# A hybrid attention and delta-rule layer on eight cores: the recurrence begun ten steps sooner, empty-state products left out, keys turned ahead of queries, the last merge in quarters, modulation weights loaded first

## The chip, the cores and the metric

The kernel runs on the eight cores of one Trainium2 chip. Each core computes 128 of the 1024 rows of the output and shares nothing with the others while it runs. The metric is the device time of the slowest core in microseconds (us). Each core has TensorE (PE in the rows: matrix products; PEld is its weight load), VectorE (DVE), ScalarE (ACT), GpSimd (POOL, unused here) and SyncE (SP), whose queue issues all transfers (DMA) in this kernel. An engine works through its own list of instructions in order; between engines only semaphores order the work.

## What is computed

One layer, cut to what matters here:

```python
mod = silu(c) @ ada_w + ada_b;  shift, scale, gate = split(mod, 3)
h = rms_norm(x, norm_g) * (1 + scale) + shift
p = h @ w_in      # q, k, v, z of attention; q, k, v, z, b, a of the delta rule; two merge gates
# (A) stick-breaking attention, 8 heads x 64, over all earlier keys
o_sb = stick_breaking_attention(rms_norm(q), rms_norm(k), v) * silu(z)
# (B) gated delta rule, 4 heads x 128, chunk by chunk:
#     S_t = a_t (I - b_t k_t k_t^T) S_{t-1} + b_t k_t v_t^T,  o_t = S_t^T q_t / sqrt(Dk),  S_0 = 0
o_dn = rms_norm(gated_delta_rule(l2(conv q), l2(conv k), conv v, beta, g)) * silu(z_dn)
y = sigmoid(merge_sb) * (o_sb @ w_branch_sb) + sigmoid(merge_dn) * (o_dn @ w_branch_dn)
out = x + gate * (y @ w_out)
```

## The kernel before

Each core gets x so shifted that its own 128 rows are the last tile of eight (tile 7, `OWN`), with zeros in front. It computes keys and values of all eight tiles for both branches, queries and everything behind them for its own tile only. Products that need accuracy are done in three passes on parts of float32 (a high half and a rest): `three`, lines 241 to 245. A `place` gives each tensor a fixed address, and many share one, so a load often has to wait until an earlier tensor is done with.

The order of everything is written out by hand, per engine, in three stages.

**Start** (`pe_start`, `act_start`, `dve_start`, `sp_start`). SyncE loads in `LOAD_ORDER`: tiles of x (x0 to x7, 512 KB), modulation weights (a0 to a7, 1 MB), key weights (w0 to w3). For each of eight column blocks kt, TensorE forms a row of modulation products (`modulation_rows`, line 353), ScalarE copies it (line 436), TensorE turns it into a column (`modulation`, line 362), ScalarE makes shift and gain and scales the key weights. ScalarE also takes the high half of each x tile (line 426) and its squares. The key products (`key_part`) run in seven parts per kt, and the modulation of kt+1 is put between them.

**Middle** (`pe_middle` and its like). TensorE works through `NZ` = 192 steps z (a step is the three passes of one kt of a key or value unit, lines 243 to 245) and then 16 pieces of own products (`own_part`, line 1779: o=0 and o=1, the own queries, eight pieces each). Tables of step numbers say after which step something else is put in: `VALUE_AT` (value rows turned by TensorE and scaled by VectorE, line 1137, the last at step 100), `KV_HI_AT` and `KV_LO_AT` (split of the next weights, lines 699 and 704), `AT_NORM` and `AT_RSQRT` (squares of the second half of the attention keys on ScalarE, line 771; sums on VectorE, line 777; root on ScalarE, lines 782 and 783; Newton steps and scaling on VectorE, lines 235 to 239 and 794). At step `AT_LEVEL` the inverses of the 32-blocks are joined (`below_32`, line 1192, which waits for all eight value scalings, because they free its bank), then come 12 steps of joining, and at `AT_SCAN` the recurrence over the eight tiles begins. For tile r it does, each with steps z between (`CUTS`): keys times state (`from_state`, line 1285; 1290 for the own queries), right side (VectorE, line 1298), product with the inverse (`solved`, line 1307), new values (line 1313), their product with the keys (`to_state`, line 1321), new state (line 1327). The state starts as zeros (line 608).

**End** (`pe_end` and its like). The own queries are normed (VectorE, to line 1833), turned and split; the keys, 1024 per pair of heads, are turned (`flip_keys`, line 251) and split; then for eight heads scores, a scan on VectorE, turns of the weights and products with the values (`values`, line 1969, which wait for `vrows`), with the own products o=2 to o=13 between. At the end the branch products (`branch_first`, `branch_last`, lines 2045 and 2053), the merge (`merge_sb`, lines 2084 and 2085), its turning (`flip_merged`), the output product (line 2111) and the gated residual (line 2119).

SyncE's queue in this stretch: two own weights (slots 2, 3), the keys `krows`, then own weight 4, which goes into the buffer of o=0 and so waits for its last piece (`own_mm` 1); behind it in the same queue 6, 7, 5, a store of values, 8 to 11, and then the two loads of `vrows` (lines 2146 and 2148).

Of the kernel before, what the change touches and what calls it, by code (L numbers as in the profile page):

```python
# [16 lines left out]
ALU = mybir.AluOpType  # L17
# [3 lines left out]
P = 128  # L21
# [16 lines left out]
def hybrid_block(nc, xT, xown, cols, ada1, adag, adab, rows_in, w1, wdn, wkv, wba, wown, const, real, out):  # L38
# [18 lines left out]
    with ctx:  # L57
# [192 lines left out]
        def turn_r(out_, in_):  # L250
# [29 lines left out]
        SUM_AT = {(4, 2): 0, (4, 5): 1, (5, 0): 2, (5, 2): 3}  # L280
        LOAD_ORDER = ("x0", "a0", "w0", "x1", "a1", "w1", "x2", "a2", "x3", "a3", "w2", "x4", "x5", "a4", "x6", "x7", "a5",
                      "w3", "a6", "kv", "a7")
# [108 lines left out]
        def pe_start(pe):  # L391
# [5 lines left out]
            for kt in range(KT - 1):  # L397
                have_parts(pe, kt)
                for i, u in enumerate(EARLY):
                    if (kt, i) in SUM_AT:  # L400
                        sum_quarter(pe, SUM_AT[kt, i])
                    if i == 1:
                        modulation_rows(pe, kt + 1)
                    if i == 3:
                        modulation(pe, kt + 1)
                    key_part(u, kt)
# [119 lines left out]
        def dve_start(dve):  # L526
# [80 lines left out]
            nc.vector.tensor_copy(identr[:], ident[:])  # L607
            nc.vector.memset(state[:], 0.0)
            low_x(0)
# [668 lines left out]
        def from_state(pe, r):  # L1278
            if r >= 1:
                pe.wait_ge(g["S"], r)  # L1280
            else:
                pe.wait_ge(g["va"], ST)
                pe.wait_ge(gate_row, GATE_ROW)
            for h in range(DNH):
                t = nc.tensor.matmul(bank(0)[:, P * h:P * h + P], dnT[:, h, P * r:P * r + P], state[:, h, :], start=True, stop=True)  # L1285
            t.then_inc(g["KS"], 1)
            if r == OWN:
                pe.wait_ge(own_ok, 1)
                for h in range(DNH):
                    t = nc.tensor.matmul(bank(1)[:, P * h:P * h + P], dnq[:, h, :], state[:, h, :], start=True, stop=True)  # L1290
                t.then_inc(g["QS"], 1)

        def right_side(dve, r):
            dve.wait_ge(g["KS"], r + 1)
            if r >= 1:
                dve.wait_ge(g["Y"], r)
            for h in range(DNH):
# [26 lines left out]
        def new_state(dve, r):  # L1324
            dve.wait_ge(g["SU"], r + 1)
            for h in range(DNH):
                t = nc.vector.scalar_tensor_tensor(out=state[:, h, :], in0=state[:, h, :], scalar=dec4[:, 2, r, h:h + 1],
# [62 lines left out]
        KV_LO_AT = {54: 2, 88: 3}  # L1390
        AT_PARTS, AT_GATE, AT_FINISH, AT_QUERY, AT_NORM, AT_RSQRT = 56, 60, 50, 66, 101, 107
        AT_LEVEL, LEVEL = 114, 12
        AT_SCAN = AT_LEVEL + LEVEL


        CUTS = [(2, 1, 2, 1, 3) if r % 2 == 0 else (4, 1, 3, 2, 3) for r in range(OWN - 1)] + [(4, 1, 3, 1, 1), (2, 1, 1, 1, 1)]
        assert AT_SCAN + sum(sum(c) for c in CUTS) == NZ + 2 * KT

# [39 lines left out]
        def pe_middle(pe):  # L1438
# [52 lines left out]
            for r in range(ST):  # L1491
                places = scan_cuts(r)
                ahead = r // 2 + 1 if r % 2 == 0 and r + 2 < ST else None
                from_state(pe, r)
                z(*places[0])
# [18 lines left out]
        def act_middle(act):  # L1514
# [44 lines left out]
            def z(a, b):  # L1559
                for n in range(a, b):  # L1560
# [12 lines left out]
                    if n == AT_QUERY:  # L1573
                        squares_q(act)
                        act.preload_act_table_set("natural_log_exp_and_others")
                        rsqrt_q(act)
                    if n in (90, AT_NORM + 1):
                        square_keys(act, 1, int(n > 90))
                    if n == AT_RSQRT:
# [488 lines left out]
        def branch_last(pe):  # L2068
            for j in range(2):
                branch_high(pe, j, 2)  # L2070
            for j in range(2):
                branch_low(pe, j, 2).then_inc(sb_mm, 1)
# [6 lines left out]

        def merge_sb(dve, j):  # L2080

            two = slice(2 * CHUNK * j, 2 * CHUNK * (j + 1))
            dve.wait_ge(sb_mm, j + 1)
            link(dve, dve_chain, nc.vector.tensor_tensor(y[:, 0, two], b_bank(j, 0), merges[:, 0, two], ALU.mult))
            nc.vector.tensor_tensor(y[:, 0, two], y[:, 0, two], y[:, 1, two], ALU.add).then_inc(y_ok2, 1)

# [3 lines left out]
        def flip_merged(pe, j):  # L2090
            pe.wait_ge(y_ok2, j + 1)
            for n in (2 * j, 2 * j + 1):
                for k in range(2):
                    at = CHUNK * n + P * k
# [69 lines left out]

        def pe_end(pe):
            flip_queries(pe, 0)
            for pair in range(PAIRS - 1):
                flip_keys(pe, pair)
# [36 lines left out]

        def act_end(act):
            high_queries(act, 0)
            for n in range(2 * PAIRS - 2):
                high_keys(act, n)
# [36 lines left out]
        def dve_end(dve):  # L2246
            low_queries(dve, 0)

            for i in range(2):
                nc.vector.memset(stick[i][:, S:S + 1], 1.0)  # L2250
            for n in range(2 * PAIRS - 2):
                low_keys(dve, n)
            scan(dve, 0)
            for n in range(2 * PAIRS - 2, 2 * PAIRS):
# [32 lines left out]
            low_gated(dve, 2)  # L2287
            for j in range(NM // 2):
                merge_sb(dve, j)
            dve.wait_ge(gate_in, 16)  # L2290
# [92 lines left out]
```

## Time and profile before

| | |
|---|---|
| median of three runs | 420.61 us (419.91 to 420.80) |
| the profiled execution | 419.19 us |
| its span, from first to last instruction, on the slowest core (core 2) | 417.3 us |
| spans of the eight cores | 411.9 to 417.3 us |
| mean granted clock of the cores | 0.986 to 1.000 |
| busy on core 2: TensorE, VectorE, ScalarE | 392.5, 269.0, 188.7 us |
| mean transfer rate over the span | 158 GB/s |

All rows are of core 2 unless they name another. Times in rows count from the span's first instruction. A timeline row reads: start, duration, engine, line, operation, out<-in, form, count, and in square brackets how long the engine had been idle and what ended that. "issue" there means that the profile shows no releaser. SPq rows are issues of transfers. The granted clock is a share of TensorE's 2.4 GHz: 1.00 or 0.50 (1.2 GHz), and shares between are means over a stretch.

### The profile page before, as it was taken

What the parts mean: (1) busy time and instruction counts of PE and PEld (TensorE: products, weight loads), DVE (VectorE), ACT (ScalarE), POOL (GpSimd) and SP (SyncE); (2) the same over time, 40 slices, a digit from 0 to 9 for tenths busy, and PEclk for the clock granted to TensorE, in tenths of its full rate; (3) what the DMA queues carried; (4) which work ended last, traced back from release to release, by engine and by line L of the source; (5) the groups of instructions that cost most, each with busy time, mean ns of one, the idle gap of its engine ahead of it and who ended that gap; (6) DMA issues with size and microseconds to landing.
All of it is one profiled execution on the core that took longest, in us unless ns stands there. A gap on an engine that the chain in (4) does not pass through costs nothing.

```text
span 417.3 us, 7402 instructions; the slowest of 8 cores (411.9 to 417.3 us)
## 1 busy us (share of the span) xinstructions
PE 392.5 (94%) x3060; PEld 340.9 (82%) x3060; DVE 269.0 (64%) x468; ACT 188.7 (45%) x369; POOL 0.2 (0%) x4
## 2 busy tenths in 40 slices
PE   5788999999999999999999999999998999998987
PEld 5566767899898889888899989999977887877865
DVE  2348659999695888999845724334445984777232
ACT  3347566569687875314133431212116572565010
POOL 0000000000000000000000000000000000000000
PEclk9999999999999999999999999999998999999999
DMA  7999950040230308754363109028069999918201
GB/s 180 294 308 322 305 142 2 6 146 2 101 103 0 103 0 275 229 201 153 141 166 62 76 29 287 20 101 291 15 193 358 281 333 300 344 25 262 122 0 50
DMA packets 27412, 66.03 MB, mean 158 GB/s; under 512 B 15730, under 2 KB 17778, under 8 KB 21876
## 3 DMA queue, kind: packets, MB, share of 16 engines
q1 hardware_dynamic: 27380, 65.57, 49.8%
q8 instruction: 24, 0.39, 0.4%
q14 instruction: 8, 0.07, 0.1%
HBM read 57.70 MB, written 7.87 MB: 157 GB/s over the span
## 4 chain that ended last, share of the span: by engine, by line
PE 80%; DMA 9%; DVE 4%; ACT 4%; issue 1%; SPq 1%; ACTq 0%
PE psum L243 14%; PE psum L244 13%; PE psum L245 13%; PE psum L1779 12%; DMA xt<-xT 8%; PE psum L251 4%; PE psum L2111 3%; PE psum L2045 2%; PE psum L1285 2%; PE psum L1307 2%; PE psum L1321 2%; DMA adagb<-adag 2%; PE psum L1904 2%; PE psum L1969 1%; PE psum L1078 1%
## 5 line engine op out<-in xcount | busy, mean ns | idle before, releaser
L243 PE MATMUL psum<-kv_hi,hhi 128*128 128x256 f32 (+1 forms) x256 | 76.8, 300 | 0.5 <-issue 0.5
L244 PE MATMUL psum<-kv_lo,hhi 128*128 128x256 f32 (+1 forms) x256 | 72.3, 282 | 0.0
L245 PE MATMUL psum<-kv_hi,hlo 128*128 128x256 f32 (+1 forms) x256 | 72.3, 282 | 0.0
L1779 PE MATMUL psum<-own_w,hown 128*128 128x256 f32 x224 | 53.4, 390 | 1.1 <-ACT merges L1799 1.1
L243 PEld LDWEIGHTS psum<-kv_hi,hhi 128*128 128x128 f32 x256 | 48.5, 190 | 3.9 <-issue 3.3
L1779 PEld LDWEIGHTS psum<-own_w,hown 128*128 128x128 f32 x224 | 42.2, 195 | 8.6 <-issue 3.3
L244 PEld LDWEIGHTS psum<-kv_lo,hhi 128*128 128x128 f32 x256 | 48.7, 190 | 0.0
L245 PEld LDWEIGHTS psum<-kv_hi,hlo 128*128 128x128 f32 x256 | 48.5, 190 | 0.0
L243 PE MATMUL psum<-hhi,w3hi 128*128 128x512 f32 (+1 forms) x96 | 35.2, 366 | 0.3 <-issue 0.3
L245 PE MATMUL psum<-hhi,w3lo 128*128 128x512 f32 (+1 forms) x96 | 34.1, 355 | 0.0
L244 PE MATMUL psum<-hlo,w3hi 128*128 128x512 f32 (+1 forms) x96 | 34.0, 354 | 0.0
L865 DVE SCALAR_TENSOR_TENSOR cacc<-dnT,par,cacc 128x1023 f32<-128x1023 f32 (+2 forms) x24 | 30.8, 1282 | 0.7
L1927 DVE TENSOR_TENSOR_SCAN stick<-stick,floor 128x1024 f32<-128x1024 f32 x8 | 18.3, 2290 | 16.9 <-ACT stick L1915 16.9
L243 PE MATMUL psum<-hhi,w1hi 128*128 128x512 f32 x64 | 27.5, 429 | 0.5 <-issue 0.5
L245 PE MATMUL psum<-hhi,w1lo 128*128 128x512 f32 x64 | 25.1, 392 | 0.0
L244 PE MATMUL psum<-hlo,w1hi 128*128 128x512 f32 x64 | 25.1, 391 | 0.0
L243 PEld LDWEIGHTS psum<-hhi,w3hi 128*128 128x128 f32 x96 | 18.1, 189 | 3.1 <-issue 0.7
L245 PEld LDWEIGHTS psum<-hhi,w3lo 128*128 128x128 f32 x96 | 18.1, 189 | 2.6
L244 PEld LDWEIGHTS psum<-hlo,w3hi 128*128 128x128 f32 x96 | 18.2, 189 | 2.4
L745 ACT ACTIVATE rowbuf<-psum,mask 128x256 f32<-128x256 f32 x16 | 7.5, 471 | 27.1 <-PE psum L245 27.1
L747 ACT COPY rowbuf<-psum 128x256 f32<-128x256 f32 x16 | 5.9, 377 | 24.9 <-PE psum L245 24.9
L243 PEld LDWEIGHTS psum<-hhi,w1hi 128*128 128x128 f32 x64 | 12.0, 188 | 5.9 <-issue 4.0
(273 smaller groups left out, 741.4 us busy)
## 6 DMA issues: line engine op xcount, KB each, us to landing
own_w<-wown SPq DMA_DIRECT2D x22, 1024.0 KB, 12.2
ada<-ada SPq DMA_DIRECT2D x8, 1024.0 KB, 14.3
xt<-xT SPq DMA_DIRECT2D x8, 512.0 KB, 12.5
kv_raw<-wkv SPq DMA_DIRECT2D x4, 1024.0 KB, 6.0
w3raw<-wdn SPq DMA_DIRECT2D x8, 512.0 KB, 4.9
adagb<-adag SPq DMA_DIRECT2D x8, 512.0 KB, 4.6
kv_scratch<-rowbuf SPq DMA_DIRECT2D x4, 1024.0 KB, 8.1
m_scratch<-inv SPq DMA_DIRECT2D x2, 1024.0 KB, 5.5
```

Of the source, the lines that this page charges most:

```text
L243: nc.tensor.matmul(out_, lh, rh, start=first, stop=False, skip_group_check=True)
L244: nc.tensor.matmul(out_, lh, rl, start=False, stop=False, skip_group_check=True)
L245: return nc.tensor.matmul(out_, ll, rh, start=False, stop=last, skip_group_check=True)
L251: return nc.tensor.transpose(out_.bitcast(F32R), in_, identr[:, :])
L865: f = nc.vector.scalar_tensor_tensor(out=acc[:, j:], in0=raw[:, 0:S - j], scalar=tap(DNH + t, TAPS - 1 - j), in1=acc[:, j:], op0=ALU.mult, ...
L1285: t = nc.tensor.matmul(bank(0)[:, P * h:P * h + P], dnT[:, h, P * r:P * r + P], state[:, h, :], start=True, stop=True)
L1307: t = nc.tensor.matmul(bank(6)[:, P * h:P * h + P], inv[:, DNH * r + h, :], rhs[:, h, :], start=True, stop=True)
L1321: t = nc.tensor.matmul(bank(7)[:, P * h:P * h + P], kr[:, r % 2, h, :], xs[:, h, :], start=True, stop=True)
L1779: t = nc.tensor.matmul(own_cols(o), hown[:, kt, :], own_w[slot(o)][:, kt, :], start=kt == 0, stop=kt == KT - 1, skip_group_check=True)
L1904: t = nc.tensor.matmul(bank(2 * i + half), qT[part, a, pair, :], kT[part, b, pair, 512 * half:512 * half + 512], start=a == b, stop=a == 1 ...
L1927: nc.vector.tensor_tensor_scan(s_, s_, floor[:][:, ::-1], 1.0, ALU.mult, ALU.max).then_inc(scan_ok, 1)
L2111: t = nc.tensor.matmul(f_cols(n), yT[:, kt, :], own_w[slot(F0 + n)][:, kt, :], start=kt == 0, stop=kt == KT - 1, skip_group_check=True)
```

## The change

Five edits, none of which changes what is computed.

1. The weights a0 are loaded ahead of x0, and in the second column block (kt = 1) the row product for kt = 2 stands after three key parts instead of one, its column product after five instead of three.
2. `AT_LEVEL` goes from 114 to 104, `AT_NORM` and `AT_RSQRT` from 101 and 107 to 92 and 98, the first squares from step 90 to 82. `VALUE_AT` stays. The last two entries of `CUTS` take the ten steps: 18 and 8 pieces where 10 and 6 stood.
3. For tile 0 there is no product with the state; the right side and the new state are copies, and the state is not zeroed.
4. The keys of the first pair are turned and split ahead of the queries.
5. In `branch_last` the rest products of the first half stand ahead of the second half's, and `merge_sb` and `flip_merged` go by quarters of 256 columns.

```diff
-        LOAD_ORDER = ("x0", "a0", "w0", "x1", "a1", "w1", "x2", "a2", "x3", "a3", "w2", "x4", "x5", "a4", "x6", "x7", "a5",
+        LOAD_ORDER = ("a0", "x0", "w0", "x1", "a1", "w1", "x2", "a2", "x3", "a3", "w2", "x4", "x5", "a4", "x6", "x7", "a5",
...
-                    if i == 1:
+                    if i == (3 if kt == 1 else 1):
                         modulation_rows(pe, kt + 1)
-                    if i == 3:
+                    if i == (5 if kt == 1 else 3):
                         modulation(pe, kt + 1)
...
         def right_side(dve, r):
-            dve.wait_ge(g["KS"], r + 1)
-            if r >= 1:
-                dve.wait_ge(g["Y"], r)
+            if r == 0:
+
+                dve.wait_ge(g["va"], ST)
+                nc.vector.tensor_copy(rhs[:], dnT[:, DNH:CT, 0:P]).then_inc(g["R"], 1)
+                return
+            dve.wait_ge(g["KS"], r)
+            dve.wait_ge(g["Y"], r)
...
             dve.wait_ge(g["SU"], r + 1)
+            if r == 0:
+                nc.vector.tensor_copy(state[:], by_head(bank(7))).then_inc(g["S"], 1)
+                return
...
-        AT_PARTS, AT_GATE, AT_FINISH, AT_QUERY, AT_NORM, AT_RSQRT = 56, 60, 50, 66, 101, 107
-        AT_LEVEL, LEVEL = 114, 12
+        AT_PARTS, AT_GATE, AT_FINISH, AT_QUERY, AT_NORM, AT_RSQRT = 56, 60, 50, 66, 92, 98
+        AT_LEVEL, LEVEL = 104, 12
...
-        CUTS = [(2, 1, 2, 1, 3) if r % 2 == 0 else (4, 1, 3, 2, 3) for r in range(OWN - 1)] + [(4, 1, 3, 1, 1), (2, 1, 1, 1, 1)]
+        CUTS = [(2, 1, 2, 1, 3) if r % 2 == 0 else (4, 1, 3, 2, 3) for r in range(OWN - 1)] + [(5, 3, 4, 3, 3), (2, 2, 2, 1, 1)]
...
-                from_state(pe, r)
+                if r:
+                    from_state(pe, r)
...
-                    if n in (90, AT_NORM + 1):
-                        square_keys(act, 1, int(n > 90))
+                    if n in (82, AT_NORM + 1):
+                        square_keys(act, 1, int(n > 82))
...
             for j in range(2):
                 branch_high(pe, j, 2)
-            for j in range(2):
                 branch_low(pe, j, 2).then_inc(sb_mm, 1)
...
+        def merge_sb(dve, n):
+
+            j, i = n // 2, n % 2
+            cols_ = slice(CHUNK * n, CHUNK * (n + 1))
             dve.wait_ge(sb_mm, j + 1)
...
+            link(dve, dve_chain, nc.vector.tensor_tensor(y[:, 0, cols_], b_bank(j, 0)[:, CHUNK * i:CHUNK * (i + 1)],
+                                                         merges[:, 0, cols_], ALU.mult))
+            nc.vector.tensor_tensor(y[:, 0, cols_], y[:, 0, cols_], y[:, 1, cols_], ALU.add).then_inc(y_ok2, 1)
...
-            pe.wait_ge(y_ok2, j + 1)
             for n in (2 * j, 2 * j + 1):
+                pe.wait_ge(y_ok2, n + 1)
...
         def pe_end(pe):
+            flip_keys(pe, 0)
             flip_queries(pe, 0)
-            for pair in range(PAIRS - 1):
+            for pair in range(1, PAIRS - 1):
                 flip_keys(pe, pair)
```

ScalarE's and VectorE's lists in the end stage follow the new order of keys and queries.

VectorE's list before, from the value scalings (`dnT`) over the split of the last weights (`kv_lo`), the sums of squares (`ss`), the Newton steps (`nt`, `rstd`) and the key scaling (`rowbuf`) to the join of the 32-blocks (`inv`):

```order
L1137 TENSOR_TENSOR dnT<-psum,c_127 128x4x128 x4
L704 TENSOR_TENSOR kv_lo_160<-kv_raw_156,kv_hi_152 128x2048
L1137 TENSOR_TENSOR dnT<-psum,c_127 128x4x128 x4
L777 TENSOR_REDUCE ss_117<-sqb 128x16 x2
L235 TENSOR_SCALAR nt_120<-ss_117 128x32
L236 TENSOR_TENSOR nt_120<-y_118 128x32
L237 TENSOR_TENSOR nt_120<-nt_120 128x32
L238 TENSOR_SCALAR nt_120<-nt_120 128x32
L239 TENSOR_TENSOR rstd_119<-y_118,nt_120 128x32
L794 TENSOR_TENSOR rowbuf<-rowbuf,rstd_119 128x1024 x2
L1215 COPY inv<-psum 32x16x32 x4
```

The same place now (lines shifted by one):

```order
L703 TENSOR_TENSOR kv_lo_160<-kv_raw_156,kv_hi_152 128x2048
L1136 TENSOR_TENSOR dnT<-psum,c_127 128x4x128
L776 TENSOR_REDUCE ss_117<-sqb 128x16
L1136 TENSOR_TENSOR dnT<-psum,c_127 128x4x128
L776 TENSOR_REDUCE ss_117<-sqb 128x16
L1136 TENSOR_TENSOR dnT<-psum,c_127 128x4x128
L235 TENSOR_SCALAR nt_120<-ss_117 128x32
L236 TENSOR_TENSOR nt_120<-y_118 128x32
L237 TENSOR_TENSOR nt_120<-nt_120 128x32
L238 TENSOR_SCALAR nt_120<-nt_120 128x32
L239 TENSOR_TENSOR rstd_119<-y_118,nt_120 128x32
L793 TENSOR_TENSOR rowbuf<-rowbuf,rstd_119 128x1024 x2
```

The sums of squares now stand between the last value scalings, and the very last of these (`L1136`, the row behind this piece) stands behind the key scaling.

TensorE's list before, from the product of the state with the keys of tile 6 to the output product of tile 7 (`own_w_174` is o=0, `own_w_175` o=1):

```order
L1285 MATMUL psum<-state,dnT 128x128 x4
L1779 MATMUL psum<-own_w_174,hown 128x256 x5
L1307 MATMUL psum<-rhs,inv 128x128 x4
L1779 MATMUL psum<-own_w_174,hown 128x256 x3
L1321 MATMUL psum<-xs,kr 128x128 x4
L1779 MATMUL psum<-own_w_175,hown 128x256 x2
L1285 MATMUL psum<-state,dnT 128x128 x4
L1290 MATMUL psum<-state,dnq 128x128 x4
L1779 MATMUL psum<-own_w_175,hown 128x256 x3
L1307 MATMUL psum<-rhs,inv 128x128 x4
L1779 MATMUL psum<-own_w_175,hown 128x256
L1341 MATMUL psum<-xr,AT 128x128 x4
```

The same place now, from the last pieces before the state product of tile 6 on, and on to the turned keys and queries:

```order
L1784 MATMUL psum<-own_w_174,hown 128x256 x2
L1322 MATMUL psum<-xs,kr 128x128 x4
L1784 MATMUL psum<-own_w_174,hown 128x256 x6
L1282 MATMUL psum<-state,dnT 128x128 x4
L1287 MATMUL psum<-state,dnq 128x128 x4
L1784 MATMUL psum<-own_w_175,hown 128x256 x4
L1308 MATMUL psum<-rhs,inv 128x128 x4
L1784 MATMUL psum<-own_w_175,hown 128x256 x2
L1345 MATMUL psum<-xr,AT 128x128 x4
L1784 MATMUL psum<-own_w_175,hown 128x256 x2
L251 MATMUL psum<-identr,krowsr 128x128 x8
L251 MATMUL psum<-identr,qrowr 128x128 x2
```

Ten steps z stand in the last two tiles now, so o=0 is completed behind the state product of tile 6 (`L1322`), not ahead of it; and eight turns of keys stand ahead of the two of queries.

## Rows read from the trace of the kernel before

**Rows 1.** page, part 1: busy us, share of the span, instructions

```profile
PE 392.5 (94%) x3060; PEld 340.9 (82%) x3060; DVE 269.0 (64%) x468; ACT 188.7 (45%) x369; POOL 0.2 (0%) x4
```

**Rows 2.** timeline, start stage, TensorE and ScalarE

```profile
27.32 1.07 PE L353 MATMUL psum<-ada,silu_c 128*32 128x256 f32 x16 [2.00 <-DMA ada<-ada]
...
35.27 1.05 ACT L426 CAST hhi<-xt 128x1024 fp32r<-128x1024 f32 x1 [1.70 <-DMA xt<-xT]
...
37.59 0.60 PE L362 MATMUL psum<-share,mrow 128*128 128x1 f32 x4 [1.12 <-ACT mrow L436]
```

**Rows 3.** core 5's timeline, and its windows (engines, then PEclk, DMA share, GB/s)

```profile
28.32 1.12 PE L353 MATMUL psum<-ada,silu_c 128*32 128x256 f32 x16 [3.13 <-DMA ada<-ada]
...
30.00:32.60 2.60, 2.60 (x10) 2.12 (x8) 0.00 (x0) 0.00 (x0) 0.00 (x0) 0.50 1.00 348
```

**Rows 4.** timeline, ScalarE and VectorE, 219 to 237 us

```profile
219.13 1.89 ACT L699 CAST kv_hi<-kv_raw 128x2048 fp32r<-128x2048 f32 x1
...
221.83 2.28 DVE L704 TENSOR_TENSOR kv_lo<-kv_raw,kv_hi 128x2048 fp32r<-128x2048 f32 x1
...
228.93 0.69 DVE L1137 TENSOR_TENSOR dnT<-psum,c 128x512 f32<-128x512 f32 x1 [1.10 <-PE psum L251]
...
230.82 1.06 ACT L771 ACTIVATE sqb<-rowbuf 128x1024 f32<-128x1024 f32 x1 [3.87 <-DVE ss L777]
...
231.91 1.22 DVE L777 TENSOR_REDUCE ss<-sqb 128x16 f32<-128x1024 f32 x1 [1.17 <-ACT sqb L771]
...
233.78 0.18 DVE L235 TENSOR_SCALAR nt<-ss 128x32 f32<-128x32 f32 x1 [0.65 <-ACT y L783]
...
234.90 2.36 DVE L794 TENSOR_TENSOR rowbuf<-rowbuf,rstd 128x1024 f32<-128x1024 f32 x2
```

**Rows 5.** timeline, TensorE, last value rows and products of the 32-blocks

```profile
228.43 0.46 PE L251 MATMUL psum<-identr,dnTr 128*128 128x128 f32 x4
...
233.55 2.21 PE L1192 MATMUL psum<-X,inv 32*32 32x32 f32 x128
```

**Rows 6.** chain of work (start, us, what), and timeline, TensorE, recurrence

```profile
246.91 0.89 PE psum L1285 x8
...
303.78 0.91 PE psum L1321 x8
...
305.88 1.16 PE L1285 MATMUL psum<-state,dnT 128*128 128x128 f32 x8 [0.35 <-DVE state L1327]
```

**Rows 7.** SyncE's timeline; vrows' landing; window; TensorE on cores 2 and 0

```profile
303.81 9.48 SPq L1753 DMA_DIRECT2D own_w<-wown  x4
...
328.10 0.33 SPq L2146 DMA_DIRECT2D vrows<-kv_scratch  x1
...
DMA to landing us min/median/max: 13.8/14.9/15.9
...
323.00:342.00 19.00, 18.69 (x102) 15.95 (x101) 16.73 (x26) 13.56 (x34) 0.00 (x0) 1.00 1.00 301
...
342.00 1.97 PE L1969 MATMUL psum<-wT,vrows 128*64 128x128 f32 x32 [0.32 <-issue]
...
340.64 1.97 PE L1969 MATMUL psum<-wT,vrows 128*64 128x128 f32 x32 [1.59 <-issue]
```

**Rows 8.** timeline, TensorE, queries' turn and own pieces, cores 2 and 0

```profile
314.64 0.36 PE L251 MATMUL psum<-identr,qrowr 128*128 128x128 f32 x2 [1.71 <-DVE qrow L1833]
...
317.16 3.26 PE L1779 MATMUL psum<-own_w,hown 128*128 128x256 f32 x8
...
315.81 1.96 PE L1779 MATMUL psum<-own_w,hown 128*128 128x256 f32 x8
```

**Rows 9.** timeline, VectorE and TensorE, the last merge

```profile
397.48 0.69 DVE L2084 TENSOR_TENSOR y<-psum,merges 128x512 f32<-128x512 f32 x1 [4.41 <-PE psum L2053]
...
398.95 0.54 PE L251 MATMUL psum<-identr,yr 128*128 128x128 f32 x4 [1.28 <-DVE y L2085]
...
405.79 0.42 DVE L2119 TENSOR_TENSOR res<-psum,gate 128x256 f32<-128x256 f32 x1 [5.57 <-PE psum L2111]
```

More of the change, by code:

```diff
@@ L607, in dve_start @@
             nc.vector.tensor_copy(identr[:], ident[:])
-            nc.vector.memset(state[:], 0.0)
             low_x(0)
@@ L1278, in from_state @@
         def from_state(pe, r):
-            if r >= 1:
-                pe.wait_ge(g["S"], r)
-            else:
-                pe.wait_ge(g["va"], ST)
+            pe.wait_ge(g["S"], r)
+            if r == 1:
                 pe.wait_ge(gate_row, GATE_ROW)
@@ L1293, in right_side @@
         def right_side(dve, r):
-            dve.wait_ge(g["KS"], r + 1)
-            if r >= 1:
-                dve.wait_ge(g["Y"], r)
+            if r == 0:
[4 more added lines that the diff above has]
+            dve.wait_ge(g["Y"], r)
             for h in range(DNH):
@@ L2078, in merge_dn @@
             nc.vector.tensor_tensor(y[:, 1, two], b_bank(j, 1), merges[:, 1, two], ALU.mult).then_inc(dn_ok, 1)
-        def merge_sb(dve, j):
-            two = slice(2 * CHUNK * j, 2 * CHUNK * (j + 1))
+        def merge_sb(dve, n):
+            j, i = n // 2, n % 2
+            cols_ = slice(CHUNK * n, CHUNK * (n + 1))
             dve.wait_ge(sb_mm, j + 1)
-            link(dve, dve_chain, nc.vector.tensor_tensor(y[:, 0, two], b_bank(j, 0), merges[:, 0, two], ALU.mult))
-            nc.vector.tensor_tensor(y[:, 0, two], y[:, 0, two], y[:, 1, two], ALU.add).then_inc(y_ok2, 1)
+            link(dve, dve_chain, nc.vector.tensor_tensor(y[:, 0, cols_], b_bank(j, 0)[:, CHUNK * i:CHUNK * (i + 1)],
+                                                         merges[:, 0, cols_], ALU.mult))
+            nc.vector.tensor_tensor(y[:, 0, cols_], y[:, 0, cols_], y[:, 1, cols_], ALU.add).then_inc(y_ok2, 1)
         def y_cols(n):
@@ L2206, in act_end @@
         def act_end(act):
+            high_keys(act, 0)
+            high_keys(act, 1)
             high_queries(act, 0)
-            for n in range(2 * PAIRS - 2):
+            for n in range(2, 2 * PAIRS - 2):
                 high_keys(act, n)
@@ L2246, in dve_end @@
         def dve_end(dve):
-            low_queries(dve, 0)
-            for i in range(2):
-                nc.vector.memset(stick[i][:, S:S + 1], 1.0)
             for n in range(2 * PAIRS - 2):
                 low_keys(dve, n)
+                if n == 1:
+                    low_queries(dve, 0)
+                    for i in range(2):
+                        nc.vector.memset(stick[i][:, S:S + 1], 1.0)
             scan(dve, 0)
@@ L2287, in dve_end @@
             low_gated(dve, 2)
-            for j in range(NM // 2):
-                merge_sb(dve, j)
+            for n in range(NM):
+                merge_sb(dve, n)
             dve.wait_ge(gate_in, 16)
```

## The prediction

> **What bounds the kernel now.** I read the page first: TensorE is busy for 94% of the span [rows 1], so an edit gains only where it takes products away or fills one of TensorE's few waits. Then the waits of TensorE with their releasers, then the timeline around each place that the change touches, and last the transfers, because two of the waits are ended by one. Three places matter.
>
> In the start, on core 2 (the slowest), TensorE waits 2.00 us for modulation weights before the third row product, and later 1.12 us at the next column product for ScalarE, which has itself just waited for a tile of x at 35.27 us [rows 2]. So whatever is won ahead of that tile is waited away at 37.59.
>
> In the middle, VectorE, which is idle most of the time, is busy around 220 to 237 us with a chain that is serial with ScalarE: split of the last weights, values, sums of key squares, root, scaling of keys [rows 4]. TensorE does not feel it, because its products of the 32-blocks come 5 us after the last value rows [rows 5].
>
> At the end of the recurrence a train of 1 MB loads begins: the first is issued at 303.81, when the first own product (o=0) frees its buffer, and from then on the queue never runs dry (DMA share 1.00 from 323 to 342). The values vrows, issued at 328.10, land 13.8 us later, at 341.9, and TensorE starts the products of the first pair at 342.00 after a wait; core 0 waits 1.59 us there [rows 7]. From the end of o=0 to the landing it is 38.1 us, and that is transfer time, not TensorE's.
>
> **The change part by part.** The sum is made against the profiled execution (span 417.3 us, time 419.19) and then laid on the median of 420.61; the difference of 1.4 us between those two is spread of executions.
>
> Load order, and two pieces of the second key tile ahead of its row product. The weights of the first tile land sooner, x0 later by the time of 1 MB (3.5 us at the 301 GB/s of rows 7); the bytes ahead of every later tile are the same, x4's among them. The two pieces fill most of the 2.00 us wait, but x4 still comes at 35.27, and the column product after it still at 37.59 [rows 2]. I count 0; bounds: +0.5 (ScalarE's first cast in front of the first row copy) and -1.5 (a core that, like core 5, waited 3.13 us and then ran at a granted clock of 0.50 [rows 3]).
>
> Recurrence ten steps sooner. The table of due times moves, but the scaling of values keeps its times, the last at step 100. Key scaling comes to step 100 too and stands ahead of it in VectorE's queue; so does each sum of squares ahead of a value scaling. The products of the 32-blocks wait for the eighth value scaling. Working VectorE's queue through with the durations of rows 4: the squares moved to step 82 push ScalarE's split of the last weights from 221.0 to 222.1; then 2.28 (low half) to 224.3, 0.69 (values) to 224.9, 1.2 (sum) to 226.1, 1.06 (squares on ScalarE) to 227.2, 1.22 (sum) to 228.4. The root costs 0.65 until VectorE goes on, the Newton steps and both scalings take 233.78 to 237.26, 3.5 us: 232.6. Then the last values, 0.69: 233.3. Before, the products began at 233.55, with 13 steps between the last value rows and them, 0.37 us each [rows 5]; ten fewer would let them begin at 229.85. They begin at 233.3: TensorE loses 3.45 us here, and the ten steps are still to be done. Bounds: 0 (if the values were in time) and 4.
>
> No products with the empty state: 0.89 us of TensorE at 246.91 go [rows 6], whole, since it waits for nothing there; on VectorE four operations become one copy, and the cover is the steps between.
>
> The last two steps refilled with 26 instead of 16 pieces. It fills two short waits of the last step (the one at 305.88 is 0.35 us [rows 6], its like stands before the output product: 0.7 together). But o=0 now ends after the state product that it preceded before: 0.91 us [rows 6] pass first. The load train starts at 303.78 + 3.45 - 0.89 + 0.91 = 307.25. The 38.1 us of transfers stay, so vrows land at 345.4 and the first pair's products begin then: +3.4 us on core 2, +3.2 to +3.4 on core 0.
>
> Keys ahead of queries. TensorE waits 1.71 us for the normed queries [rows 8]; eight key turns now fill about 0.8 of it. On core 2 the granted clock fell behind that wait, and the eight own pieces took 3.26 us, on core 0 without the fall 1.96 [rows 8]: 1.3 us more. Both gains lie ahead of vrows, so they count 0: without them TensorE would come to the first pair at about 341 to 342, and it waits until 345.4, some 4 us.
>
> Clock. Four us of waiting is more than the 3.13 us behind which core 5 fell to 0.50 [rows 3]; the 2.6 us left of the stall at the 32-blocks is more than the 1.71 us behind which core 2 fell. Each fall costs about 1.3 us [rows 8], nothing to 1.7 by how far it lies under the wait. I count both, because the slowest of eight cores counts: +2.6. Waits of 2.00 us [rows 2] passed without a fall, so the lower bound is 0.
>
> Last merge in quarters. Before, the first half of the branch product is done at 397.4, VectorE takes 0.69 + 0.69 us, and TensorE waits 1.28 us to 398.95 [rows 9]. Now it is done two products earlier, estimated at 0.4 us, since one of the eight own passes of half their width takes 0.245 [rows 8], and a quarter takes 2 x 0.42 [rows 9] where a half took 1.38: the first turn can start 0.9 earlier, the output product, which needs two quarters turned and copied, 0.8. The last quarter comes 0.1 later than the second half did, but TensorE reaches it later still. -0.8; bounds -1.2 and +0.2. The rows give 0.69 us for 512 columns and 0.42 for 256, so some 0.15 us are paid per instruction. The Trainium skill (VectorE: DVE Perf Modes, the section on the TRN2 errata) has that as a rule, a fixed extra latency per instruction, and it speaks against quarters: four more instructions, 0.6 us. By it, if the last quarter decided, this term would be +0.1 and the sum 426.5; by the rows it is the first quarter that TensorE stands for.
>
> Sum: 3.4 + 2.6 - 0.8 = +5.2 us. 419.19 + 5.2 = 424.4 for a profiled execution, 420.61 + 5.2 = 425.8 against the median. That both falls strike the slowest core in full is not certain; I take 425.6.
>
> **Rivals.**
> The values come in time: if VectorE had worked its queue off by 229.85, because the links of its chain overlap more than I let them, TensorE would lose nothing there. The load train then starts at 303.78 - 0.89 + 0.91, as before; vrows land as before; what is left is the merge: 419.8. For it: VectorE's 1.1 us gaps between the value scalings [rows 4]. Against: the chain of sum, squares, sum, root, scaling is serial, and every link has its row. It decides below some 1 us of lateness.
>
> Faster, by TensorE's work alone: if vrows didn't bind, all of TensorE's gains would count: -0.89 - 0.7 - 0.8 - 1.3 - 0.8 = -4.5, 416.1 without the stall. The place is the first pair's products; it holds if vrows land before TensorE arrives. Against: core 0's 1.59 us there [rows 7].
>
> The stall comes, but the train does not bind (its transfers closing up by 3 us): 3.45 - 0.89 - 0.7 - 0.8 - 0.8 = +0.3, 420.9. Against: DMA share 1.00.
>
> **How the numbers follow.** The stall with the late vrows: 0.80, its own range 422.5 (no fall of the clock) to 428. The values in time: 0.09, around 419.8. Faster by TensorE's work: 0.05. The stall without the train: 0.06, about 420.9. What a measurement of this kernel can tell from no change is 0.2%, 0.84 us: under 419.77 is faster, above 421.45 slower. Faster: the 0.05, and two thirds of the 0.09: 0.11. Same: the rest of it and most of the 0.06: 0.09. Slower 0.80. The range leaves out the fast rivals' lower part and the top of the first: 419.8 to 427.8.
>
> **What would show it.** The products of the 32-blocks wait some 2.5 us on VectorE's dnT; if they wait less than 1, the first step fails. The first own load after the recurrence is issued near 307 on core 2; the products of the first pair wait 3 us or more with vrows landing just then; if they wait less than core 0 did, the load train was not the bound. The granted clock falls behind either wait. The products with the state are 8 fewer. The wait for y shrinks from 1.28 to under 0.5. If the start ends more than 1 us sooner on core 2, x4 did not bind it. The prediction is wrong if the first pair's products begin no later than before.

## The result and the profile after

The changed kernel takes 433.91 us (median of six executions, 432.81 at the lowest), the kernel before 421.37 in the same runs: a ratio of 1.0276, 95% interval 1.0216 to 1.0335. It is slower by 2.8%, where the prediction said slower by 1.2% and at most 427.8 us. Medians here and below are over all executions; the ratios leave disturbed ones out, so the two need not agree.

The cores, from the changed kernel (the slowest is core 3; the rows of before were read on core 2, so core 2 is shown too):

```profile
core 2: 427.5 us, clock 0.960
core 3: 432.0 us, clock 0.960
core 6: 424.2 us, clock 0.967
```

The page of the slowest core: busy time, and the granted clock in 40 slices.

```profile
PE 404.1 (94%) x3052; PEld 352.0 (81%) x3052; DVE 267.5 (62%) x465; ACT 188.9 (44%) x369; POOL 0.2 (0%) x4
...
PEclk9899999999999999999998559999999998999999
```

There are 8 products fewer than in [rows 1], yet TensorE is busy for 11.6 us longer at the same share (core 3 now, core 2 then). It does the same work more slowly, and the clock row says where: two slices at half the clock, the 23rd and 24th of 40 (each 10.8 us, so 238 to 259 us), and a lower one ahead of them.

The timeline of VectorE and TensorE there, core 2 of the changed kernel; it answers to [rows 4, 5]:

```profile
225.70 0.68 DVE L1136 TENSOR_TENSOR dnT<-psum,c 128x512 f32<-128x512 f32 x1
226.43 0.18 DVE L235 TENSOR_SCALAR nt<-ss 128x32 f32<-128x32 f32 x1
...
227.54 2.36 DVE L793 TENSOR_TENSOR rowbuf<-rowbuf,rstd 128x1024 f32<-128x1024 f32 x2
229.82 0.68 DVE L1136 TENSOR_TENSOR dnT<-psum,c 128x512 f32<-128x512 f32 x1
...
230.65 3.62 PE L1191 MATMUL psum<-X,inv 32*32 32x32 f32 x128 [2.54 <-DVE dnT L1136]
```

The last value scaling stands behind Newton steps and key scaling, as the order of the queue said, and TensorE waits 2.54 us for it (2.5 on every core). But look at what follows: the 128 products of the 32-blocks take 3.62 us where they took 2.21 [rows 5]. The same core's windows (the number behind the parentheses is the granted clock):

```profile
226.00:229.70 3.70, 1.80 (x15) 1.47 (x13) 3.48 (x8) 0.84 (x3) 0.00 (x0) 1.00 0.00 0
229.80:253.60 23.80, 22.95 (x343) 21.33 (x344) 4.46 (x8) 4.53 (x8) 0.00 (x0) 0.50 0.12 46
253.60:270.00 16.40, 16.40 (x157) 15.90 (x158) 5.01 (x12) 3.66 (x7) 0.00 (x0) 1.00 0.34 106
```

From the wait on, the clock stays at its lower level (0.50, 1.2 GHz) for 23.9 us although TensorE is busy nearly all the time. On the eight cores the low stretch is 20.5 to 27.3 us long; before, no core fell there. How it ends, in the timeline of the same core:

```profile
248.24 1.97 PE L1251 MATMUL psum<-inv,T 64*64 64x64 f32 x16
...
253.16 0.41 PE L245 MATMUL psum<-kv_hi,hlo 128*128 128x256 f32 x1
253.50 0.67 PE L1224 MATMUL psum<-ident,inv 64*64 64x64 f32 x8
...
254.32 0.28 PE L244 MATMUL psum<-kv_lo,hhi 128*128 128x256 f32 x1
```

Between the levels of small blocks stand only two or three steps of wide products (0.41 us a product in the low stretch, 0.28 outside it). On this core the clock comes back only once four such steps follow one another, from 250.69, at the start of the recurrence proper; on core 3, low for 27.3 us, later.

The second place is the first pair's products, to be laid beside [rows 7]. The timeline of SyncE's queue and of TensorE on core 2, and in the last row TensorE on core 3:

```profile
313.38 7.54 SPq L1758 DMA_DIRECT2D own_w<-wown  x4
...
333.51 0.33 SPq L2152 DMA_DIRECT2D vrows<-kv_scratch  x1
...
350.22 2.19 PE L1974 MATMUL psum<-wT,vrows 128*64 128x128 f32 x18 [3.12 <-issue]
...
355.79 3.22 PE L1974 MATMUL psum<-wT,vrows 128*64 128x128 f32 x32 [4.27 <-issue]
```

How long the two loads of vrows take from issue to landing, core 2:

```profile
DMA to landing us min/median/max: 16.6/18.4/20.1
```

And the window around the wait, core 2:

```profile
349.20:356.00 6.80, 5.78 (x37) 5.13 (x38) 0.91 (x2) 0.00 (x0) 0.00 (x0) 0.50 1.00 318
```

From the first load to vrows' landing it is 333.5 + 16.6 - 313.4 = 36.7 us, against 38.1 before: the train keeps its length but for 1.4 us, and it starts 9.6 us later. All eight cores wait here, 1.3 to 4.6 us, and on six the clock falls again, for 3.4 or 6.8 us. The queries' turn and the last merge, core 2, beside [rows 8, 9]:

```profile
321.12 0.85 PE L251 MATMUL psum<-identr,krowsr 128*128 128x128 f32 x8 [0.55 <-ACT qrow L1796]
322.27 0.36 PE L251 MATMUL psum<-identr,qrowr 128*128 128x128 f32 x2 [0.30 <-DVE qrow L1838]
...
408.02 0.42 DVE L2089 TENSOR_TENSOR y<-psum,merges 128x256 f32<-128x256 f32 x1 [3.95 <-PE psum L2058]
...
408.96 0.37 PE L251 MATMUL psum<-identr,yr 128*128 128x128 f32 x2 [0.30 <-DVE y L2091]
409.76 0.36 PE L251 MATMUL psum<-identr,yr 128*128 128x128 f32 x2 [0.42 <-DVE y L2091]
```

### The profile page after: what moved, and what is told of

Same layout as the page of the kernel before. It is cut to its first block, busy times and chain, and to the rows that moved or that the text cites. A ratio compares the mean times of both kernels' runs of the same rounds, so it can differ in the third digit from the quotient of the medians.

```text
span 432.0 us, 7383 instructions; the slowest of 8 cores (422.8 to 432.0 us)
## 1 busy us (share of the span) xinstructions
PE 404.1 (94%) x3052; PEld 352.0 (81%) x3052; DVE 267.5 (62%) x465; ACT 188.9 (44%) x369; POOL 0.2 (0%) x4
## 4 chain that ended last, share of the span: by engine, by line
PE 80%; DMA 8%; ACT 5%; DVE 4%; issue 2%; SPq 1%; ACTq 0%
PE psum L243 14%; PE psum L245 13%; PE psum L244 13%; PE psum L1784 12%; DMA xt<-xT 8%; PE psum L2117 3%; PE psum L251 3%; PE psum L1308 2%; PE psum L2050 2%; PE psum L1974 2%; PE psum L1322 2%; PE psum L1909 1%; PE psum L1282 1%; PE psum L1077 1%; PE psum L1238 1%
## 5 line engine op out<-in xcount | busy, mean ns | idle before, releaser
L243 PE MATMUL psum<-kv_hi,hhi 128*128 128x256 f32 (+1 forms) x256 | 79.5, 311 | 0.5 <-issue 0.5
L244 PE MATMUL psum<-kv_lo,hhi 128*128 128x256 f32 (+1 forms) x256 | 74.5, 291 | 0.0
L245 PE MATMUL psum<-kv_hi,hlo 128*128 128x256 f32 (+1 forms) x256 | 74.5, 291 | 0.0
L243 PEld LDWEIGHTS psum<-kv_hi,hhi 128*128 128x128 f32 x256 | 50.6, 198 | 4.1 <-issue 3.7
L1784 PE MATMUL psum<-own_w,hown 128*128 128x256 f32 x224 | 52.3, 385 | 1.1 <-ACT merges L1804 1.1
L244 PEld LDWEIGHTS psum<-kv_lo,hhi 128*128 128x128 f32 x256 | 51.0, 199 | 0.0
L245 PEld LDWEIGHTS psum<-kv_hi,hlo 128*128 128x128 f32 x256 | 50.9, 199 | 0.0
L529 DVE TENSOR_TENSOR hlo<-xt,hhi 128x1024 fp32r<-128x1024 f32 x8 | 9.8, 1224 | 12.8 <-ACT hhi L426 12.6
## 6 DMA issues: line engine op xcount, KB each, us to landing
own_w<-wown SPq DMA_DIRECT2D x22, 1024.0 KB, 11.7
```

The source lines that it names most:

```text
L243: nc.tensor.matmul(out_, lh, rh, start=first, stop=False, skip_group_check=True)
L244: nc.tensor.matmul(out_, lh, rl, start=False, stop=False, skip_group_check=True)
L245: return nc.tensor.matmul(out_, ll, rh, start=False, stop=last, skip_group_check=True)
L529: nc.vector.tensor_tensor(hlo[:, :, kt, :], tok(xt[:, kt]), cast(hhi[:, :, kt, :]), ALU.subtract).then_inc(hlo_ok, 1)
L1784: t = nc.tensor.matmul(own_cols(o), hown[:, kt, :], own_w[slot(o)][:, kt, :], start=kt == 0, stop=kt == KT - 1, skip_group_check=True)
```

## The experiments

**Theory A:** the wait in front of the 32-block products makes the clock fall, and the small products behind it keep it low. **Theory B:** the recurrence begun ten steps sooner does that by itself, since ten steps of wide products ahead of the small ones are gone. The train of loads is a term of its own in both.

**Values first.** VectorE scales the values ahead of what else is due at a step:

```diff
             for n in range(AT_LEVEL):
+                if n in VALUE_AT:
+                    scale_values(dve, VALUE_AT[n])
...
-                if n in VALUE_AT:
-                    scale_values(dve, VALUE_AT[n])
```

> The changed kernel, with VectorE's scaling of the values put ahead of everything else that is due at the same step (the sum of key squares and the key scaling now come behind it). Theory A (the wait for the eighth value scaling, 2.55 us in the changed kernel, is what the clock falls behind, and the products of small blocks that follow run low for 24 us): the wait before the first 32-block products shrinks to under 0.5 us, the granted clock stays at 1.00 from 229 to 257, the recurrence up to the output product takes about 11 us less, the time is 419.5 to 421.5. Theory B (the recurrence begun ten steps sooner lets the clock fall by itself, since ten steps of wide products ahead of the small ones are gone): the wait shrinks as well, but the clock still falls for 20 us or more, and the time is 430 to 432.

Measured: 425.86 us (420.20 to 428.52), between the two forecasts. The four executions differ: in the fastest no core has a mean clock under 0.987, in each of the others two or three cores have 0.964 to 0.973. In the one that was traced (427.34 us) the wait shrank to 0.7 us, not under 0.5: three steps do not cover the way from the last turn through VectorE. Six cores kept the clock; cores 0 and 7 fell to 0.50 for 23.9 us, right behind the 32-block products. Windows of core 0 and of core 3, same stretch, same 0.7 us of wait ahead of it:

```profile
229.40:253.20 23.80, 23.80 (x241) 21.81 (x240) 5.24 (x8) 4.28 (x8) 0.00 (x0) 0.50 0.11 45
...
229.40:253.20 23.80, 23.18 (x334) 21.81 (x334) 7.63 (x14) 5.11 (x10) 0.00 (x0) 1.00 0.20 74
```

Core 0 is busy for the whole stretch and does 241 products where core 3 does 334. One and the same code runs at either level, and not alike on all cores. That speaks for A, though the time missed its forecast; that the wait of 0.7 us brings the fall is not shown by this run alone.

**The wait filled.** Twenty wide products whose results nothing reads, ahead of the 32-blocks:

```diff
+            for i in range(20):
+                nc.tensor.matmul(bank(6)[:, 0:CHUNK], hhi[:, 0, i % KT, :], kv_hi[2][:, i % KT, :], start=True, stop=True,
+                                 skip_group_check=True)
             below_32(pe, 0)
```

> The changed kernel, with twenty more products of 256 columns, whose results nothing reads, ahead of the first 32-block products: at 0.12 us each they take some 2.4 us, so the values still come as late, but TensorE works while it waits. Theory A in its narrow form (the idle time makes the clock fall): no fall, the 2.5 us stay lost, the time is 423.5 to 425.5. Theory B (the recurrence begun sooner brings the fall): the fall of 24 us stays and the time is 432 to 435.

Measured: 430.70 us, ratio 1.0229 (1.0179 to 1.0278). Neither forecast. The wait went (at most 0.2 us left) and the 32-block products ran at the full clock. But then six cores fell for 13.7 us, one for 3.4, one not at all. Core 0's timeline:

```profile
233.61 0.88 PE L1206 MATMUL psum<-inv,T 32*32 32x32 f32 x42
235.72 1.79 PE L1206 MATMUL psum<-inv,T 32*32 32x32 f32 x86 [1.23 <-issue]
```

And its window behind that:

```profile
236.80:250.40 13.60, 13.60 (x104) 12.46 (x99) 3.24 (x6) 2.22 (x4) 0.00 (x0) 0.50 0.01 2
```

TensorE stands still for 1.23 us in the middle of the corner products, with nothing that the profile shows to wait for; the fall comes right behind. All eight cores have this stop, 0.86 to 1.52 us long; the core that kept the clock had 1.11. So the experiment moved the idle time instead of removing it. What the stop is was not found out. That a fill of wide products alone would have kept the clock is not shown by it.

**The kernel before with a late value.** The last value scaling goes behind half of the key scaling; all else as before:

```diff
                     newton_keys(dve, 1)
-                    scale_keys(dve, 1)
+                    scale_keys(dve, 1, (0,))
+                    scale_values(dve, ST - 1)
+                    scale_keys(dve, 1, (1,))
```

> The kernel before, with the last value scaling moved behind the first half of the key scaling in VectorE's queue: the values are ready at about 236.7 on core 2 where TensorE wants them at 233.55, a wait of some 3.2 us, with all thirteen steps of wide products still between the last value rows and the 32-blocks. Theory A: the clock falls behind this wait and stays low for some 20 us; 3.2 us of wait and 8 to 10 us of slow products, the time is 431 to 435. Theory B, or the prediction's price of one short fall: at most 3.4 us of low clock, the time is 423.5 to 426.

Measured: 429.69 us, ratio 1.0191 (1.0133 to 1.0249), between the two forecasts. The wait is only 1.45 us, less than half of what I had worked out, and still five cores fall for 20.5 us; three keep the clock behind the same wait. The timelines of core 2, whose second group of 32x32 products already runs at the low clock, and of core 5, which doesn't fall:

```profile
231.71 2.21 PE L1192 MATMUL psum<-X,inv 32*32 32x32 f32 x128 [1.45 <-DVE dnT L1137]
235.66 3.62 PE L1207 MATMUL psum<-inv,T 32*32 32x32 f32 x128
...
231.59 2.21 PE L1192 MATMUL psum<-X,inv 32*32 32x32 f32 x128 [1.45 <-DVE dnT L1137]
234.99 2.21 PE L1207 MATMUL psum<-inv,T 32*32 32x32 f32 x128
```

Core 2's window behind the 32-blocks:

```profile
234.40:254.80 20.40, 20.40 (x224) 18.81 (x223) 4.55 (x9) 3.35 (x7) 0.00 (x0) 0.50 0.09 35
```

Here the thirteen wide steps stand where they always stood, and nothing of the change is in the kernel. The wait suffices: B is not needed, and the prediction's price of one short fall is refuted. What one such fall costs can be read inside this run: from the 32-blocks to the output product the five cores take 85.3 to 85.4 us, the three others 77.3 to 77.6, so some 8 us.

**The values two steps sooner.** Values first, and 70 instead of 72:

```diff
-        VALUE_AT = {72 + 4 * r: r for r in range(ST)}
+        VALUE_AT = {70 + 4 * r: r for r in range(ST)}
```

> The changed kernel with the value scalings first among what is due at their step on VectorE, and all eight of them two steps sooner on TensorE and VectorE, so that five steps of wide products instead of three lie between the last value rows and the 32-blocks. Theory A (idle time just ahead of or among the small products makes the clock fall, and the small products keep it low): no wait there and no fall between 225 and 260 on any core. The wait for vrows stays at 2 to 4 us, with its fall of 3.4 to 6.8 us, so the time is 418.5 to 420.5. Theory B (fewer wide products ahead of the small ones are enough): falls of 13 to 24 us on most cores, 428 to 432.

Measured: ratio 1.0016 (0.9994 to 1.0037), median 421.94, some 1.5 us over theory A's forecast but far from B's. No wait ahead of the 32-blocks, no fall in the recurrence on any core, with the recurrence still begun ten steps sooner: B is out. The waits for vrows stay, 1.6 to 5.5 us on the eight cores, and five of them fall behind these. Core 2's timeline:

```profile
226.78 2.21 PE L1191 MATMUL psum<-X,inv 32*32 32x32 f32 x128
...
305.84 1.16 PE L1345 MATMUL psum<-xr,AT 128*128 128x128 f32 x8
```

From the 32-blocks to the output product it is 79.06 us at the full clock. In the changed kernel the output product stands at 318.5 on core 2, 87.9 us behind the 32-blocks: the low clock costs 8.8 us there, 10.9 on core 3, and 7.9 to 9.2 on the others.

**More wide products between the levels.** The changed kernel with its wait, but 24 steps instead of 12 between the levels of small blocks, taken from the end of the recurrence:

```diff
-        AT_LEVEL, LEVEL = 104, 12
+        AT_LEVEL, LEVEL = 104, 24
...
-            z(at, at + 3)
+            z(at, at + 6)
```

> The changed kernel with the wait of 2.5 us left as it is, and twice as many steps of wide products between the levels of small ones (24 instead of 12; the last two steps of the recurrence then have 14 pieces). Theory A with its second half (it is the small products, with so little wide work between them, that keep the clock low): the clock still falls behind the wait, but comes back sooner, after at most 14 us, and the recurrence takes 3 to 5 us less than in the changed kernel: 427.5 to 431. Rival (the low stretch has a length of its own once the clock has fallen behind a wait of this size): 20 to 24 us low, 432 to 435.

Measured: 425.46 us, ratio 1.0093 (1.0058 to 1.0128), 8.5 us less than the changed kernel (7.7 by the two ratios) and even better than forecast. Core 2's timeline:

```profile
231.28 3.62 PE L1191 MATMUL psum<-X,inv 32*32 32x32 f32 x128 [2.53 <-DVE dnT L1136]
```

Its windows, during the low clock and behind it:

```profile
231.10:237.80 6.70, 6.52 (x142) 6.49 (x143) 0.03 (x1) 2.31 (x4) 0.00 (x0) 0.50 0.39 159
237.80:260.00 22.20, 22.20 (x324) 20.77 (x324) 5.82 (x9) 5.40 (x10) 0.00 (x0) 1.00 0.33 110
```

The same wait, the same fall, but in the fifth of the six wide steps that now follow the first level the clock is back: 3.4 to 6.8 us low in place of 20.5 to 27.3. This is the second half of theory A, shown: it isn't the wait that makes the fall long, but the work that stands behind it.

**The loads of vrows sooner.** SyncE's queue, in four kernels: the changed one, the one with the values two steps sooner, the changed one with the recurrence back at its old step (AT_NORM 101, AT_RSQRT 107, AT_LEVEL 114, 16 pieces in the last two steps), and the kernel before:

```diff
-            load_own(sp, 9)
-            load_own(sp, 10)
-            load_own(sp, 11)
...
             sp.dma_start(vrows[:, 1], kv_dram[3]).then_inc(v_in[1], 16)
+            load_own(sp, 9)
+            load_own(sp, 10)
+            load_own(sp, 11)
```

> The changed kernel with one more edit: both loads of vrows ahead of the own weights 9, 10 and 11 in SyncE's queue. The wait of 2.5 us at the 32-blocks and the low clock behind it stay as they are. If the train of loads is a term of its own: the wait at the first pair's products (1.3 to 4.6 us by core) goes, and with it the clock's fall there (3.4 to 6.8 us on six of eight cores): 426.5 to 429.5 in place of 433.9. Rival (the late start of the train, not the order of its loads, holds vrows up): 432 to 434.

Measured: 427.44 us, ratio 1.0125 (1.0077 to 1.0172), 6.5 us less than the changed kernel. The wait for vrows is gone on all eight cores, and so is every fall behind it; the one in the recurrence is as it was (20.5 to 27.3 us). The late train was a term of its own, worth 6.5 us with its falls.

> The same as the run with the values two steps sooner, and in SyncE's queue both loads of vrows stand ahead of the own weights 9, 10 and 11. If the train of loads is what the first pair's products wait for, as the prediction says: vrows land about 7 us after the last load issued ahead of them, the wait of 2 to 4 us at the first pair falls under 0.5, the clock's fall there goes, and the time is 415 to 417.5. Rival: own weights 9 to 11 now come late and a wait of the same size stands at their products: 418.5 to 420.5.

Measured: 415.76 us, ratio 0.9885 (0.9841 to 0.9928). Core 2, vrows from issue to landing:

```profile
DMA to landing us min/median/max: 7.3/8.4/9.5
```

TensorE at the first pair, in the timeline of the same core:

```profile
336.32 1.97 PE L1974 MATMUL psum<-wT,vrows 128*64 128x128 f32 x32
```

vrows land 7.3 us after their issue in place of 16.6, TensorE doesn't wait, and no own weight comes late in its turn. No core falls after the start stage but for the last microseconds.

> The changed kernel with the recurrence back at its old step, the last two steps filled as before, and both loads of vrows ahead of the own weights 9, 10 and 11. No wait at the 32-blocks and no fall of the clock in the recurrence; TensorE's gains (products with the empty state 0.9, keys ahead of queries 0.8, one clock fall 1.3, merge 0.8) now all count: 416 to 417.5. Against the run with the recurrence sooner and the same loads it tells what ten steps sooner are worth by themselves: -0.7 (two short waits filled) if the transfer no longer binds.

Measured: 416.89 us, ratio 0.9887 (0.9825 to 0.9950). The two can't be told apart. From the end of the start to the end of the span both take 334.2 to 335.9 us on every core, so ten steps sooner are worth nothing as written: the two short waits that they fill, 0.7 us, come back as a longer wait at the value rows (1.4 us in all against 0.7), where VectorE's split of the last weights now stands in the way. I had expected 0.7 of gain.

> The kernel before, with the two loads of vrows ahead of the own weights 9, 10 and 11 and nothing else. There the wait at the first pair is 0.3 us on the slowest core and up to 1.6 on others that end sooner: TensorE gains at most that, so 419.5 to 420.8 against 420.6 to 421.1 of the kernel before, no change that can be told. Rival (TensorE waits there for more than the trace of one execution shows): 418.5 or less.

Measured: ratio 0.9959 (0.9917 to 1.0001), median 422.33. A gain of up to 3.5 us or none; neither the forecast of no change nor its rival is refuted.

**The recurrence at its old step, loads as before.**

> The changed kernel with the recurrence back at its old step and the last two steps filled with 16 pieces as before; load order, no products with the empty state, keys ahead of queries and the merge in quarters stay. Prediction's terms: the values of the first pair still land when they did, so only the merge counts, -0.8 us: 419.8 (419.3 to 420.3). Rival (all of TensorE's gains count, as the first pair's products don't wait for the transfer): 417 to 418.5. Rival (one of the other edits costs something of its own): 421 or more.

Measured: 431.71 us, but the four executions lie between 417.90 and 435.90, too far apart to be read. The same kernel again:

> The same kernel as in the run with the recurrence back at its old step, whose executions were mostly disturbed: load order, no products with the empty state, keys ahead of queries and merge in quarters, the loads in their old order. If vrows bind, as the prediction has it: the first pair waits 1 to 2.5 us where the kernel before waited 0.3 to 1.6, and of TensorE's gains only the merge's 0.8 counts: 419.3 to 420.5. Rival: all count, 416 to 417.5, as in the run that also has the loads of vrows sooner.

Measured: ratio 0.9965 (0.9931 to 1.0000), that is about 419.4 us (median 421.10). By the ratio as forecast: the first pair waits 1.1 to 2.7 us on the eight cores, and little more than the merge is won. With vrows sooner (ratio 0.9887) the other gains count as well. The prediction's reading that the train swallows what TensorE wins ahead of it is borne out.

## Why the prediction was wrong, step by step

The direction was right; the price of the first fall of the clock was mis-sized, and with it the range. On core 2 the start, too, came out otherwise than said.

- **Start, 0.** The 2.00 us wait is gone, the column product waits 0.35 instead of 1.12 us. On core 2 the start ends 1.8 us sooner, on others later; over the eight cores its end is at 76.4 us on the mean before and 76.5 now. The term of 0 held on the mean, but not its reason: by the prediction's own sign (more than 1 us sooner on core 2) this step failed there. ScalarE still waits for x4, 0.63 us, but on core 2 the tile came 1.5 us sooner, at 33.81 in place of 35.27. The clock fell in the start on five cores, between 14 and 22 us and for 3.4 or 6.8 us; before on four, for 3.4 us each.
- **The stall.** VectorE's queue, worked through with durations from the trace, let the 32-blocks begin at 233.3. Measured on core 2: 230.65, and this core ran 2.64 us ahead of the trace of before by then (a Newton step of the queries on VectorE ahead of all this stands at 214.89 before, at 212.25 now), so 233.29. The 3.45 us that the sum uses are the 2.54 us in front of the 32-blocks and two waits of 0.47 and 0.31 us at the value rows before them; where its 2.6 us "left" come from the prediction doesn't say. Held.
- **No products with the empty state, refill, keys ahead.** 8 products fewer; no wait for the state in the last steps; the queries' 1.71 us are 0.55 + 0.30, and no core falls behind them any more. Held; of these the sum has, by the start of the train, the products with the empty state (-0.89) and the later end of o=0 (+0.91).
- **The train.** 36.7 us instead of 38.1, a wait of 3.1 us on core 2 and up to 4.6 where "some 4" were forecast. Held; that it starts at 313.4 and not near 307 comes from the last point: 307.25, less the 2.64 us by which core 2 ran ahead, plus the 8.8 us of the low clock, is 313.4.
- **Merge in quarters, -0.8.** The turns wait 0.30 and 0.42 us instead of 1.28, and from the end of the last pair's products to the end of the span core 2 needs 24.5 us, before 25.3: -0.8. The quarters take 0.42 us each: the fixed extra per instruction of the Trainium skill (VectorE: DVE Perf Modes, section on the TRN2 errata) is there, eight of 0.42 being 3.4 us of VectorE against four of 0.69, 2.8; but nobody waits for the last of them.
- **Clock: the step that failed.** "Each fall costs about 1.3 us" was read from falls that stand among wide products [rows 8] and applied to one among small products. The fall at the first pair cost up to twice that (3.4 or 6.8 us low, the pair products and what follows 1.6 to 2.8 us longer). The one at the 32-blocks stayed for 20.5 to 27.3 us and cost 8.8 us on core 2 and 10.9 on core 3: 7.5 to 9.6 more than the term. 425.6 and these make 433.1 to 435.2; 433.91 was measured. That this sum fits so well is in part luck, as on core 2 the dearer fall at the first pair (+1.5) and the shorter train (-1.4) cancel. With wide work behind the same wait the low time shrinks to 3.4 to 6.8 us and the time to 425.46; that this is the prediction's figure is luck as well, for in its trace no core falls at the first pair, a fall which the prediction counted.

The Trainium skill (TensorE: Matmul & The Clock Gate, section "HAM oscillation — how this bites in real kernels") tells of waits between groups of products behind which the next group starts at half rate, and prices the loss at half of the low time. The first is what the runs show. By the second, the loss for 23.9 us would be some 12 us, an estimate; core 2 lost 8.8. In these rows the small products take 1.6 to 1.7 times as long at the low clock, not twice: 3.62 us for 128 of 32x32 against 2.21, and 1.97 for sixteen of 64x64 against 1.14 in the run with the values two steps sooner.

What stays open: what the stop of 0.86 to 1.52 us among the corner products of the filled kernel is, and why, behind the same short wait, some cores fall and others don't (0.7 us: two of eight; 1.45: five; 2.54: all).

## What to carry to other kernels

The price of a fall of the clock is set by the work behind it: look at what TensorE does in the next 20 us, and where it is many small products with little wide work between, keep even a wait of 1 us away from it, or put wide products between. Before a step of a hand-written order is moved, work out the in-order queues of the engines that feed it, and put first what the bottleneck waits for; here two lines of order were worth 11.7 us by the medians (427.44 to 415.76) and some 10 by the two ratios. A gain that lies ahead of a train of loads counts only once the load that is needed first also stands first in its queue.

## What the hardware showed that I had not expected

A busy TensorE can stay at 1.2 GHz: 22.95 us busy of 23.80, and no rise, through the levels of small blocks with two or three wide steps between them. On other cores the same instructions ran at 2.4 GHz throughout (core 3 in the run with the values first, core 5 in the one with the late value, all eight in the one with the values two steps sooner), so this stretch of work doesn't bring the clock down by itself, it only didn't bring it back. And behind a wait of 1.45 us at that place five cores of eight fell, behind 0.7 us two, behind none nobody, while a wait of 2.00 us among the products of the start [rows 2] had passed without a fall.
